# Causal mask moved from VectorE to identity products on TensorE, with another issue order at the stage borders

## What was changed

In diagonal blocks the score product stays open, and a second product of the identity with a 128 x 128 mask of 0 or -30000 is added to it in PSUM before the exponential; the minimum on VectorE is gone. The diagonal units of a query group come in another order, and both heads' sums are closed together after the last unit. The casts of the expert weights to DRAM are issued after query groups 2 and 6 where they were after 4 and 8. In phase 1 the first three tiles are loaded ahead of the weight casts, and the small weights for the rotary key come later. In phase 3 half of the output weights, the router's, LayerNorm's and W_out are issued after the first chunks of work. In phase 4 three look-ups are issued ahead of the first fetch.

```diff
-BIG = 2.0 ** 127
+NEG = -30000.0
...
-    k.dma(wv[:], win[:, :, OV:OV + 512], w=["wv"], cast=True)
-    k.dma(wcqf[:], win[:, :, OF:OF + 392], w=["wcqf"], cast=True)
-    k.dma(wckv[:], win[:, :, OCKV:OCKV + 256], w=["wckv"], cast=True)
-    k.pool("memset", wkr[:, :, 32:64], 0.0, w=["wkr"])
-    k.dma(wkr[:, :, 0:32], win[:, :, OKR:OKR + 32], w=["wkr"], cast=True)
-    for s_ in range(3):
-        k.pool("memset", vst[s_][:], 1.0, w=[("vst", s_)])
-    k.dve("tensor_scalar", out=vst[2][:], in0=vst[2][:], scalar1=C.padcol[:, 0:1], scalar2=None, op0=ALU.mult,
-          r=["padcol", ("vst", 2)], w=[("vst", 2)])
-    k.dve("tensor_scalar", out=wkr[:, :, 64:80], in0=wkr[:, :, 16:32], scalar1=-1.0, scalar2=None, op0=ALU.mult, r=["wkr"], w=["wkr"])
-    k.dve("tensor_copy", out=wkr[:, :, 80:96], in_=wkr[:, :, 0:16], r=["wkr"], w=["wkr"])
...
+    for i in range(3):
+        load(i % NX, i)
     load_ln_params(k, ln_g, ln_b)
+    k.dma(wv[:], win[:, :, OV:OV + 512], w=["wv"], cast=True)
+    k.dma(wcqf[:], win[:, :, OF:OF + 392], w=["wcqf"], cast=True)
+    k.dma(wckv[:], win[:, :, OCKV:OCKV + 256], w=["wckv"], cast=True)
+
+    def part_a():
+        for s_ in range(3):
+            k.pool("memset", vst[s_][:], 1.0, w=[("vst", s_)])
+        k.dve("tensor_scalar", out=vst[2][:], in0=vst[2][:], scalar1=C.padcol[:, 0:1], scalar2=None, op0=ALU.mult,
+              r=["padcol", ("vst", 2)], w=[("vst", 2)])
+        k.pool("memset", wkr[:, :, 32:64], 0.0, w=["wkr"])
+        k.dma(wkr[:, :, 0:32], win[:, :, OKR:OKR + 32], w=["wkr"], cast=True)
+
+    def part_b():
+        k.dve("tensor_scalar", out=wkr[:, :, 64:80], in0=wkr[:, :, 16:32], scalar1=-1.0, scalar2=None, op0=ALU.mult, r=["wkr"], w=["wkr"])
+        k.dve("tensor_copy", out=wkr[:, :, 80:96], in_=wkr[:, :, 0:16], r=["wkr"], w=["wkr"])
...
-        at(lambda i: load(i % NX, i), t + 7)
+        at(lambda i: load(i % NX, i) if i > 2 else None, t + 7)
+        if t == -2:
+            part_a()
+        if t == 8:
+            part_b()
...
             us.append([(j, kb, 0, 0, False)])
     for j in range(2):
         us.append([(j, qb0, 0, 0, True)])
-    us.append([(j, qb0 + 2, 2, 256 * j, True) for j in range(2)])
     for j in range(2):
         us.append([(j, qb0 + 1, 1, 0, True), (j, qb0 + 3, 3, 384, True)])
+    us.append([(j, qb0 + 2, 2, 256 * j, True) for j in range(2)])
     return us
...
-    def post(hpg, gi, j):
...
-        if j == 1:
-            ocnt[0] += 1
-        if True:
+        ocnt[0] += 1
+        for j in range(2):
...
-        if j == 1:
-            k.dma(C.OR[g0:g0 + n, co:co + 128].rearrange("(q p) c -> p q c", p=128), ost[oc][:, 0:nq].rearrange("p q j d -> p q (j d)"),
-                  r=[("ost", (oc, 0)), ("ost", (oc, 1))], w=[("OR", (hpg, gi))])
+        k.dma(C.OR[g0:g0 + n, co:co + 128].rearrange("(q p) c -> p q c", p=128), ost[oc][:, 0:nq].rearrange("p q j d -> p q (j d)"),
+              r=[("ost", (oc, 0)), ("ost", (oc, 1))], w=[("OR", (hpg, gi))])
...
-        if gi in (4, 8):
-            e = 2 * hpg + (gi == 8)
+        if gi in (2, 6):
+            e = 2 * hpg + (gi == 6)
             gate = [("ost", ((ocnt[0] - 1) % 3, 0))]
             k.dma(C.WB[l][e * 128:(e + 1) * 128, :].rearrange("p (a b) -> (p a) b", b=2048),
                   C.w_moe[l, e].rearrange("p (a b) -> (p a) b", b=2048), r=gate, w=[("WB", (l, e))], cast=True)
...
-                     rhs=qT[s_][0:Dk, j, g0 + qt * 128:g0 + qt * 128 + w_], start=True, stop=True,
+                     rhs=qT[s_][0:Dk, j, g0 + qt * 128:g0 + qt * 128 + w_], start=True, stop=not diag,
                      r=kvk("kT", s_, gi) + kvk("qT", s_, gi), w=[("bank", bk)])
+                if diag:
+                    k.pe("matmul", C.bank[bk][:, off:off + 128], lhsT=C.identb[:], rhs=C.cmask[:], start=False, stop=True,
+                         r=["identb", "cmask"], w=[("bank", bk)])
 
     def expo(si):
         st = steps[si]
         base = UN * (si % 3)
         nb = len(st)
         w_ = 256 if st[0][1] == 0 else 512
-        P = pb[si % NS]
-        k.act("activation", out=P[:, 0:nb, 0:w_], in_=C.psall[:, base:base + nb, 0:w_], func=AF.Exp, scale=calls[st[0][0] // 4][4],
-              r=[("bank", base + b) for b in range(nb)], w=[("pb", (si % NS, b)) for b in range(nb)])
-        for b, (hpg, gi, u, first, last, newg) in enumerate(st):
-            offs = [off for (j, kb, qt, off, diag) in u if diag]
-            if len(offs) == 2:
-                d = offs[1] - offs[0]
-                v = P[:, b, :].rearrange("p (x c) -> p x c", c=128)[:, offs[0] // 128:offs[1] // 128 + 1:d // 128, :]
-                k.dve("tensor_tensor", out=v, in0=v, in1=cm, op=ALU.min, r=["cmask", ("pb", (si % NS, b))], w=[("pb", (si % NS, b))])
-            elif offs:
-                v = P[:, b, offs[0]:offs[0] + 128]
-                k.dve("tensor_tensor", out=v, in0=v, in1=C.cmask[:], op=ALU.min, r=["cmask", ("pb", (si % NS, b))], w=[("pb", (si % NS, b))])
+        k.act("activation", out=pb[si % NS][:, 0:nb, 0:w_], in_=C.psall[:, base:base + nb, 0:w_], func=AF.Exp, scale=calls[st[0][0] // 4][4],
+              r=[("bank", base + b) for b in range(nb)], w=[("pb", si % NS)])
...
                     k.pe("matmul", C.bank[6 + j][:, q * VW:(q + 1) * VW], lhsT=pb[si % NS][:, b, c0:c0 + 128],
-                         rhs=vv[s_][:, kb, j * VW:(j + 1) * VW], start=False, stop=(kb == qb0 + nq - 1 and q == nq - 1),
-                         r=[("pb", (si % NS, b))] + kvk("vv", s_, gi), w=[("bank", 6 + j)])
-                if kb == qb0 + nq - 1:
-                    post(hpg, gi, j)
+                         rhs=vv[s_][:, kb, j * VW:(j + 1) * VW], start=False, stop=(kb == qb0 + (2 if nq == 4 else 0) and q == nq - 1),
+                         r=[("pb", si % NS)] + kvk("vv", s_, gi), w=[("bank", 6 + j)])
             if last:
+                post(hpg, gi)
                 background(hpg, gi)
...
-    for h_ in range(2):
+
+    def load_wo(h_):
         for (w_, src, wn) in ((wof, fwo, "wof"), (wom, mwo, "wom")):
             k.dma(w_[:, :, h_ * 512:(h_ + 1) * 512], src[:, :, h_ * 512:(h_ + 1) * 512], w=[(wn, 4 * h_ + c) for c in range(4)], cast=True)
-    k.dma(wo[:], C.w_out[l].rearrange("(kc p) c -> p kc c", p=128), w=["wo"], cast=True)
-    rt.load()
+
+    load_wo(0)
     for i in range(4):
         o_trans(i)
-    for i in range(NX):
-        load_h(i)
-    k.dma(C.gbc[:], bcast_row(C.ln1_g[l], D), w=["gbc"])
-    k.dma(C.bbc[:], bcast_row(C.ln1_b[l], D), w=["bbc"])
...
-        if st == 5:
+        if st == 1:
+            load_wo(1)
+            rt.load()
+            k.dma(C.gbc[:], bcast_row(C.ln1_g[l], D), w=["gbc"])
+            k.dma(C.bbc[:], bcast_row(C.ln1_b[l], D), w=["bbc"])
+        if st == 2:
+            k.dma(wo[:], C.w_out[l].rearrange("(kc p) c -> p kc c", p=128), w=["wo"], cast=True)
+        if 3 <= st < 3 + NX:
+            load_h(st - 3)
+        if st == 6:
...
-    look(0)
-    fetch(0)
-    look(1)
-    fetch(1)
-    look(2)
-    fetch(2)
-    for t in range(3, 6):
+    for t in range(3):
         look(t)
+    for t in range(3):
+        fetch(t)
+        look(3 + t)
...
-    c["c_cmask"] = np.where(kk > qq, 0.0, BIG).astype(np.float32)
+    c["c_cmask"] = np.where(kk > qq, NEG, 0.0).astype(np.float32)
```

More of the change, by code:

```diff
@@ L834, in attention @@
     k.dma(C.cmask[:], C.c_cmask, w=["cmask"], cast=True)
-    cm = C.cmask[:].unsqueeze(1).broadcast_to([128, 2, 128])
     zt = k.psb("zt", [128, XROWS // 128], I32)
@@ L868, in attention, with post @@
     ocnt = [0]
-    def post(hpg, gi, j):
+    def post(hpg, gi):
         g0, n = AGROUPS[gi]
```

## The computation

```python
for i in range(DEPTH):                                            # DEPTH = 2
    mix = hybrid_mixer(h, ...)      # one projection, two attentions, gated merge, W_out
    h = layer_norm(ALPHA * h + mix, ...)
    ffn = grouped_moe(h, ...)       # 16 experts, top 2 of one group of 4
    h = layer_norm(ALPHA * h + ffn, ...)
# each attention, 8 heads: FoX has 64 channels and a decay, MLA 64 + 32 rotary channels
s = einsum("bhqd,bhkd->bhqk", q, k) * scale     # FoX: + decay[q] - decay[k]
s = where((ki <= qi) & (ki >= N_PAD), s, -1e30)
o = softmax(s) @ v
```

## Where the time went without the edit

| | |
|---|---|
| median of 3 runs | 6226.75 us (6186.5 to 6291.83) |
| profiled execution | 6181.5 us, span of its slowest core 6180.0 us |
| TensorE busy | 4978.1 us, 81% of the span |
| ScalarE busy | 3294.6 us, 53% (exponentials 2188.9 us, 2256 of them) |
| VectorE busy | 2053.7 us, 33% (mask 150.3 us, 656 instructions) |
| chain that ended last | TensorE 67%, DMA 12%, VectorE 9%, ScalarE 2% |

### One profiled run, no edit

One profiled execution on the slowest core, in us unless ns is written; L12 is line 12 of the kernel. 1 busy time (PEld: TensorE's weight loads), 2 busy tenths in 40 slices (PEclk: granted clock), 3 DMA queues, 4 the chain that ended last, 5 costly groups with the idle time before them and its releaser, 6 DMA issues.

```text
span 6180.0 us, 123407 instructions; the slowest of 8 cores (6130.2 to 6180.0 us)
## 1 busy us (share of the span) xinstructions
PE 4978.1 (81%) x39164; PEld 2779.7 (45%) x39164; DVE 2053.7 (33%) x4088; ACT 3294.6 (53%) x3962; POOL 1410.5 (23%) x1464
## 2 busy tenths in 40 slices
PE   5798999998879995677467899999888799847730
PEld 3444555544434443455233455555444344435520
DVE  5542100111114655232683401111111165543258
ACT  4535777789982331223353377777999433212221
POOL 3330000000002433343451200000000134343458
PEclk8796555589999997889698855555999899978965
DMA  6544212233323545887873422221432344369978
GB/s 177 145 130 86 48 31 41 58 63 61 71 46 99 90 110 101 264 307 255 246 248 108 126 42 52 46 56 35 85 66 41 81 92 111 79 171 310 332 267 272
DMA packets 400570, 780.17 MB, mean 126 GB/s; under 512 B 205989, under 2 KB 276517, under 8 KB 375040
## 3 DMA queue, kind: packets, MB, share of 16 engines
q1 hardware_dynamic: 308640, 509.74, 29.1%
q0 software_dynamic: 91296, 262.54, 17.5%
HBM read 602.82 MB, written 330.06 MB: 151 GB/s over the span
## 4 chain that ended last, share of the span: by engine, by line
PE 67%; DMA 12%; DVE 9%; issue 7%; ACT 2%; POOL 1%; another core or an unknown queue 1%; SPq 1%; DVEq 0%; POOLq 0%; ACTq 0%
PE psall L207 67%; DVE lnx L207 3%; DMA out<-lnx 2%; DMA wm_top<-WB,widx 2%; DVE lst L207 1%; DMA wm<-WB 1%; ACT pb L207 1%; DMA orow<-OR 1%; DMA wm_top<-WB 1%; DMA yb<-YG,yidx 1%; POOL lmv L207 1%; DMA wkr<-w_in 0%; DMA kT<-KFx 0%; DVE zr L207 0%
## 5 line engine op out<-in xcount | busy, mean ns | idle before, releaser
L207 ACT ACTIVATE pb<-psall 128x1024 bf16<-128x1024 f32 (+1 forms) x2256 | 2188.9, 1069 | 463.2 <-PE psall L207 426.6
L207 PE MATMUL psall<-qT,kT 68*128 68x512 bf16 (+6 forms) x4896 | 1852.7, 478 | 43.2 <-DMA vv<-Vf 25.8
L207 PEld LDWEIGHTS psall<-vv,pb 128*128 128x128 bf16 x17952 | 1086.4, 117 | 1083.7 <-issue 1042.9
L207 PE MATMUL psall<-vv,pb 128*128 128x65 bf16 x17952 | 1225.2, 220 | 83.8 <-DVE pb L207 16.5
L207 DVE TENSOR_TENSOR pb<-pb,cmask 128x256 bf16<-128x256 bf16 (+1 forms) x656 | 150.3, 263 | 2228.8 <-ACT pb L207 2227.3
L207 ACT ACTIVATE sg<-psall 128x512 bf16<-128x512 f32 (+1 forms) x288 | 160.0, 561 | 625.4 <-PE psall L207 501.4
L207 PEld LDWEIGHTS psall<-qT,kT 68*128 68x128 bf16 (+1 forms) x4896 | 405.0, 117 | 81.8 <-issue 68.5
L207 DVE TENSOR_TENSOR tt<-psall,sg 128x512 f32<-128x512 f32 (+1 forms) x288 | 182.9, 643 | 444.8 <-PE psall L207 287.9
L207 POOL TENSOR_TENSOR mT<-tt,tt 128x512 bf16<-128x512 f32 (+1 forms) x144 | 184.0, 1278 | 623.4 <-DVE tt L207 537.3
L207 PE MATMUL psall<-xT,wm 128*128 128x256 bf16 x1536 | 211.1, 305 | 116.6 <-DVE xT L207 43.3
L207 POOL DMA_DIRECT2D wgm_top<-w_in x16 | 9.1, 570 | 1271.4 <-DVE zr L207 1271.4
(11 more groups left out here) (205 smaller groups left out, 6124.3 us busy)
## 6 DMA issues: line engine op xcount, KB each, us to landing
YG<-ys SPq DMA_DIRECT2D x96, 1024.0 KB
Hs<-lnx SPq DMA_DIRECT2D x132, 512.0 KB
lnx<-Hs SPq DMA_DIRECT2D x131, 512.0 KB
WB<-w_moe POOLq DMA_DIRECT2D x32, 1536.0 KB
wm_top<-WB SPq DMA_DIRECT2D x16, 1536.0 KB
wm<-WB SPq DMA_DIRECT2D x16, 1536.0 KB
lnx<-x SPq DMA_DIRECT2D x33, 512.0 KB
orow<-OR SPq DMA_DIRECT2D x66, 256.0 KB
```

Source lines behind the costliest of these rows:

```text
L207: ins = getattr(eng, o.meth)(*o.args, **kw)
```

## Expected

It took TensorE at half clock to bound the first attention and ScalarE the second. With the clock lifted and 85 us of added work hidden, 6227 - 90 (borders) - 350 (clock) gave about 5790 us; it predicted 5800 us, range 5740 to 6230 us.

## On the chip

The kernel now needs 5.3% less time.

The changed kernel took 5891.83 us (median of 4 runs, 5840.51 to 5944.47) against 6259.29 us before (median of 4 runs, 6186.5 to 6325.04), a ratio of 0.9465 with a 95% interval of 0.9326 to 0.9605. It is faster by about 5%, within the range that was forecast, 92 us above the time that was forecast. In some executions of every kernel the cores of one die show a lower granted clock and the time is some per cent longer; the ratio leaves them out, and so do the ratios and the first-named times of the experiments.

A forecast was written before the change was run, and what follows sets the result against it.

The forecast's parts named there:

- TensorE's clock in FoX: First attention: identity products on 128 partitions likelier than not lift the clock from 0.50 early; 350 us less counted.
- how long the clock stays up: First attention: the clock rises early and stays up, for 350 us counted of 405 us.
- the group ends: First attention: closing both heads' sums together, 0.3 us for each of 72 query groups, 20 us; hidden if the clock rises.
- the full term: First attention at the high clock throughout: 8 pairs x 141 exponentials x 0.359 us = 405 us less.
- That the clock, once up, would hold: After the first 96-partition products the clock rises within a microsecond or two, then holds through stretches with gaps.
- The cost of the products: First attention: 528 identity products at 0.126 us each add about 65 us at the low clock; hidden if it rises.
- if the clock stayed low: First attention stays at 0.50: 6222 us by the sum, about 6280 us in the strongest opposite case; no separate chance given.
- The cost of the joint closing: First attention: both heads' sums closed at each query group's end, 0.3 us for each of 72 groups, 20 us.
- The borders: TensorE's waits at the start, before the gates and before the experts: about 20, 18 and 7 us off, both layers 90 us.

## Looking back

### Why the prediction was right

The prediction was faster by over 2%, at 5800 us within 5740 to 6230 us. The time was 5891.83 us, a ratio of 0.9465 (0.9326 to 0.9605).

- **The main cause is TensorE's clock in FoX.** The prediction said that the first attention, FoX, stood at half clock although TensorE never idled, that products of the identity with the mask, on all 128 partitions, would probably lift it, and that this would decide between a gain of 7% and none. So it was, though the reason given, the 128 partitions, is not shown: the products with v use them too, and ran all through FoX at 0.50 before. As measured: before, the granted clock was 0.50 (1.2 GHz) in all FoX stretches of all cores, with TensorE busy 187.20 of 189 us and 142 exponentials done in that time. After, it was 0.79 on the mean over cores and layers, and 119 exponentials took 111 us where it stood at 1.00. FoX fell from 1523.5 to 1236.9 us for both layers, 287 us of the 314 us by which the spans' mean fell.
- **The two halves were tried apart.** With the identity products in FoX as the only change, VectorE's mask, unit order and borders as before, FoX took 1249.7 us and the kernel 5948 and 5963 us, against 6204 us of the kernel before on the same chip, 4.0% less. With everything but those products, FoX stayed at 0.50 and took 1556.6 us, and the kernel was 0.7% faster than before (0.2 to 1.3%). The products, not the relief of VectorE and not the borders, made most of the gain.
- **The term that was mis-sized is how long the clock stays up.** The prediction counted 350 us of a full 405 us (8 head pairs, 141 exponentials each, 1.331 - 0.972 us), and let the products and the group ends hide. The measured 287 us is short because the clock, once up, did not stay: it fell 76 times in the 16 FoX stretches, 72 times at the border of a query group, and came back mostly at the diagonal of a later group, up to 160 us on. At such a border TensorE waited for VectorE to close both heads' sums, 1.0 us at the longest on core 1; of the borders with a wait of 0.9 us or more that were reached at a higher clock, 159 of 206 kept it, so the wait alone does not decide it. With the old order of units and the sums closed apart, and all the rest as changed, there were 21 falls, FoX took 1118.2 us, 405 us less than before, and the kernel 5678 us, a ratio to before of 0.9136 (0.9057 to 0.9216). That this is the full term to the microsecond is luck: at the high clock FoX took 0.933 us an exponential and not the 0.972 us that was counted after the second attention, MLA, while the 21 falls cost time.
- **That the clock, once up, would hold was read from a single border.** The prediction took from core 4, second layer, that the clock rises within a microsecond or two of the first 96-partition products and then holds. Over all 16 borders from FoX to MLA in the trace of the kernel before, the rise came 0.6 to 11.3 us after the first such product, within 2 us at 6 of them, and at 7 of them the clock fell back to 0.50 before it held. So that trace already showed rises that did not last.
- **The cost of the products** was put at 65 us if the clock stayed low, and hidden if it rose. It was hidden where the clock was up: FoX at 1.00 ran at 0.933 us an exponential with ScalarE as the bound. No run has the products with the clock low all through, so the 65 us were not measured. **The cost of the joint closing** was put at 20 us at the low clock; FoX with the closing and the new order, and without the products, took 33 us more than before.
- **The borders** were put at 90 us. By the traces they gave 64: 38 at the two starts (about 40 were counted), 26 ahead of the gates (36 were counted), and none ahead of the experts (14 were counted), where the wait for the first gathered rows stayed: 33.29 us before and 32.19 us after on core 1, and 64.7 and 64.1 us for both layers on the mean of cores. MLA gave 19 us that were not counted.
- **What was not foreseen is a third level of the clock.** In the profiled execution of the changed kernel the projections and phase 3 took 64 us more than before on the mean of cores, since pairs of cores ran long stretches at a granted clock of 0.81; on the cores that stayed out of it the same stages together took about 8 us less than before. In the second layer, phase 3 took 647 and 656 us on cores 0 and 1, whose mean clock was 0.79 there, and 558 us on core 6, at 0.96. Such stretches were in the trace of the kernel before too, for a fifth of that time; whether the change brings them is open.

Together: 440 us were counted (350 and 90), and the spans' mean fell by 314 us. FoX gave 63 us less than counted, the borders 26 us less, and the projections and phase 3 took 64 us; MLA gave 19 us more, and the experts and the last LayerNorm 9 us more.

The Trainium skill (TensorE: Matmul & The Clock Gate, Part 1) gives half rate as the state of an idle array and full rate as that of a busy one. The trace does not agree for FoX, and the measurement decides: TensorE was busy for 187.20 of 189 us there, and stayed at half rate for the 762 us that FoX took in each layer.

### What to carry to other kernels

Read the granted clock of each stage beside its busy share: a stage that is 99% busy at 0.50 has time to give, and work added to TensorE can pay if it lifts the clock; add products alone and look at the clock of that stretch. Check a reading of the clock on every core and layer of the trace: here one border showed a rise that held, and 7 of 16 did not. Then look at where the clock falls: here 71 of 76 falls lay at group borders where TensorE waited 1.04 us or less, and a fall left up to 160 us of half clock behind it (34 us in the median), far more than the wait itself. Going back to the old order of units, with each head's sums closed while the other head's products run, took FoX from 1236.9 to 1118.2 us; which of the two counts is open.

### What the runs showed of the hardware

- The granted clock of TensorE stayed at 0.50 for 762 us in 16 of 16 stretches whose score products use 68 partitions, with 187.20 of 189 us busy where it was read, and never once rose there; with 66 products of 128 partitions and 128 columns added for each head pair it rose 90 times, without any other change. The products with v, 128 partitions and 65 columns, ran there before at 0.50.
- The rise did not follow each time: of 164 groups of the changed kernel whose end was reached at 0.50, the clock rose at 82.
- At 0.81 the clock went in pairs of neighbouring cores (0 and 1, 2 and 3, 4 and 5, 6 and 7), not in dies, and in no trace were the two pairs of a die at 0.81 at the same time, each core's trace taken from its own start: added over the cores it lasted 2.2 ms in the trace before and 11.9 ms in that of the changed kernel, 6.3 ms with the products only, 4.9 ms with the sums closed apart, 0.7 ms with FoX at 0.50 again. One profiled execution each: that a faster FoX prolongs these stretches fits the numbers, and isn't shown; some began at 61 us, long before FoX. The Trainium skill (TensorE: Matmul & The Clock Gate, Part 1, on the peak-current limiter) states a level of 13/16 for a whole die; the level agrees, 0.81, and the pairs do not.
